# Output-projection weights split during the units, kept in DRAM, and loaded into the buffer that the last input projection empties

## The chip, the cores and the metric

The kernel runs on one core of one Trainium2 chip, in a single launch. The metric is the time of that launch on the device in microseconds; less is better. The kernel before has a median of 2107.25 us over three runs (2106.31 to 2108.01).

## The reference

One decoder layer on `x` of 2048 positions by 1024 channels, all in float32:

```python
h = rmsnorm(x, norm_mix)
x_lru, g_lru, v_cm, g_cm = split(h @ w_in, 4)          # 512 columns each
c = causal_depthwise_conv(x_lru, conv4_w, conv4_b)     # width 4
y_lru = rg_lru(c, gate weights and biases, lambda) * gelu(g_lru)
d = causal_depthwise_conv(v_cm * sigmoid(g_cm), dw31_w, dw31_b)   # width 31
y_cm = silu(layernorm(d, cm_ln_g, cm_ln_b))
y = concat(rmsnorm(y_lru, out_norm_lru), rmsnorm(y_cm, out_norm_cm))
x = x + y @ w_out                                      # the output projection
h = rmsnorm(x, norm_ffn)
x = x + (silu(h @ w_gate) * (h @ w_up)) @ w_down       # 1024 -> 2816 -> 1024
return rmsnorm(x, norm_final)
```

`rg_lru` makes two block-diagonal gate products of `c`, two sigmoids, an exponential and a square root, and a linear recurrence over the positions.

## The kernel before

**Precision.** Each float32 product is made of three passes of TensorE on operands split in two: a high part, rounded by a copy of ScalarE (ACT), and a low part, the remainder, subtracted by GpSimd (POOL) or VectorE (DVE). So `product` (L1710) issues three matmuls per chunk of 128 rows: high by high, high by low, low by high.

**Order of the work.** The five engines' programs and SyncE's DMA queue (SP) are written out by hand, each a fixed sequence; semaphores tie them together. All DMAs are issued by SP, in its program's order. There is no planner.

**The units.** Two halves of 1024 positions by four column groups give eight units `u`, each with two input projections `project(2u)` and `project(2u+1)` of 96 matmuls (L1800). A projection fills four PSUM banks: two tiles of 512 positions (`st`) by two column blocks (`e`). In `pair` (L1721) the loops run over `st`, `e`, then the eight chunks `k`. ACT copies the banks out (`evacuate`, L949) and frees them: for an odd projection the copy into `xl`, a GeLU, a second copy into `xl`, then the first terms of the short convolution and a second GeLU. POOL sums the short convolution (`short_sums`), makes the recurrence's input (`scan_input`) and then `c_lo`, which the gate products need. DVE runs the 31 taps of the long convolution (`conv31`, L1495), with other work put in at numbered taps: the recurrence of the unit before (`scan`, tap 22, or 11 in the last unit). The normalised input `h_hi`, `h_lo` of the current half lies in one 64 KB buffer. In unit 3 the second half's rows of `x` are normalised and transposed between the other steps of ACT, DVE and TensorE (`x_std`, `x_norm`, `turn_x`, `x_hi`, `x_lo`).

**The norms.** The first 512 positions (m = 0) of the two groups are loaded back from DRAM and normalised during units 5 to 7; `norm_swish(0)` on ACT is in unit 7, and SP stores its result (`store_swish`). The positions m = 1 to 3 follow later. For m = 2 and 3 the steps (mean, variance, sums) are put between output rows by `NORM_STEP`, and the y rows 8 and 12 can only be loaded once the swish of their m is stored.

**The output rows.** Sixteen rows `w` of 128 positions, each four products (two groups of four chunks by two column halves) of 12 matmuls. A row needs its y in high and low part (`load_y` on SP, `y_split` on ACT, `y_lo_part` on POOL), the split weights `wo_hi`, `wo_lo`, and its four banks free (`add_row` on DVE adds them to the residual). Then `row_std` (ACT) and `hn` (DVE; two buffers) give the row's normalised form, TensorE transposes it behind the next row (`turn_h2`, L1863), ACT copies the transposes (`h2_copy`) and SP stores them for the feed-forward part.

**The weights of the output projection before the change.** `wo_hi` and `wo_lo` lie in the buffer of `h_hi` and `h_lo`, so they are written only after the last input projection. `load_w_out` (L428) loads them in four pairs of rows through the two buffers of the input weights, `w_out_hi` (L1114) scales and rounds them on ACT, `w_out_lo` (L1466) subtracts on DVE at taps 12, 14, 17 and 19 of the last unit's convolution. TensorE waits for them once ahead of each group of row 0:

```python
if w == 0:
    pe.wait_ge(s_wlo, PPAIRS + WOQ // 2 * (group + 1))
```

After the last projection TensorE does the column sums of m = 0, the last unit's gate products, the mean of m = 1, row 0, then sums and variance of m = 1, and row 1.

## Time and profile before

| what | value |
|---|---|
| median of 3 runs | 2107.25 us |
| profiled execution: its own time | 2107.95 us |
| its span, first to last instruction | 2106.2 us |
| TensorE busy | 1975.9 us, 94% |
| VectorE busy | 1155.1 us, 55% |
| ScalarE busy | 783.4 us, 37% |
| GpSimd busy | 1063.9 us, 51% |
| mean granted TensorE clock | 0.975 |
| chain that ended last | PE 72%, DVE 11%, issue 8%, POOL 4% |
| one tap of the long convolution on DVE (232 of them) | 1288 ns |

Times are microseconds from the start of the span unless marked ns. PE is TensorE's matmuls, PEld its weight loads, SPq the DMA queue of SyncE. L12 is line 12 of the kernel. In a row of a timeline the bracket at the end is how long the engine stood idle before the instruction, and who released it. The granted clock is 1.00 at full speed. The page's list of DMA issues gives the median time from issue to landing: 5.0 us for the 1 MB load of `nd` from `d_scr`, 4.3 us for the 0.25 MB load of `y_raw` from `y_scr`.

### The profile page before, as it was taken

Reading aid. Unit: us, or ns where it says so; the run is one execution under the profiler, and the core shown is the slowest. Engines: PE = TensorE matmul, PEld = TensorE weight load, DVE = VectorE, ACT = ScalarE, POOL = GpSimd, SP = SyncE. Lnnn points to the kernel's source line nnn. Section 1 sums busy time; section 2 is a strip of 40 time slices with the busy share of each in tenths; the row PEclk is TensorE's granted clock in tenths of the full one; section 3 lists DMA queues with packets and bytes.
Section 4 is the critical chain, followed back from the end, with each engine's and each line's share of the span. In section 5 each row is a group of like instructions: output and inputs, shape, how many; then the busy total and the mean of one; then the engine's idle time right before and its main releaser. Section 6 shows DMA issues by size and latency. Waiting matters only on the chain.

```text
span 2106.2 us, 23378 instructions
## 1 busy us (share of the span) xinstructions
PE 1975.9 (94%) x8602; PEld 1606.7 (76%) x8602; DVE 1155.1 (55%) x1205; ACT 783.4 (37%) x896; POOL 1063.9 (51%) x384
## 2 busy tenths in 40 slices
PE   6999899969998799999999899999998999999998
PEld 5887787847887677777777677777776888888886
DVE  5999899987546443434335433333341554574556
ACT  6366766674533432323324333232232111232112
POOL 2476559764524555655454445554544353443431
PEclk9999999979999899999999899999999999999999
DMA  5223222156675234323126232231237222252211
GB/s 157 60 71 107 83 92 69 60 200 203 215 243 158 85 114 143 112 90 103 61 70 199 74 97 65 70 105 60 70 101 301 98 100 100 80 199 80 100 59 80
DMA packets 213392, 238.60 MB, mean 113 GB/s; under 512 B 9902, under 2 KB 165550, under 8 KB 210010
## 3 DMA queue, kind: packets, MB, share of 16 engines
q1 hardware_dynamic: 213338, 237.89, 34.5%
q8 instruction: 33, 0.54, 0.1%
q14 instruction: 21, 0.17, 0.0%
HBM read 172.84 MB, written 65.01 MB: 113 GB/s over the span
## 4 chain that ended last, share of the span: by engine, by line
PE 72%; DVE 11%; issue 8%; POOL 4%; ACT 2%; DMA 2%; SPq 1%; DVEq 0%; ACTq 0%; POOLq 0%
PE ps L1716 17%; PE ps L1718 17%; PE ps L1717 17%; PE acc L1716 7%; PE acc L1718 6%; PE acc L1717 6%; DVE t_sum L1571 5%; DVE acc L1532 1%; DVE x L1694 1%; DVE x L1685 1%; PE ps L1741 1%; DVE wo_lo L1471 1%; POOL t_lo L815 1%; DVE gt L1605 1%; ACT p5s L1245 1%
## 5 line engine op out<-in xcount | busy, mean ns | idle before, releaser
L1532 DVE SCALAR_TENSOR_TENSOR acc<-glu,par,acc 128x1024 f32<-128x1024 f32 x232 | 298.9, 1288 | 7.2
L809 POOL TENSOR_TENSOR b_lo<-m_raw,b_hi 128x1536 fp32r<-128x1536 f32 x44 | 155.8, 3542 | 280.5 <-ACT b_hi L1171 280.5
L815 POOL TENSOR_TENSOR t_lo<-t_sum,t_hi 128x2048 fp32r<-128x2048 f32 x44 | 202.5, 4603 | 121.7 <-ACT t_hi L1176 121.7
L1685 DVE TENSOR_TENSOR x<-x,ps 128x512 f32<-128x512 f32 x264 | 179.5, 686 | 118.5 <-PE ps L1718 105.8
L876 POOL TENSOR_TENSOR f_lo<-f_raw,f_hi 128x2048 fp32r<-128x2048 f32 x22 | 102.3, 4648 | 255.2 <-ACT f_hi L1312 255.2
L1716 PE MATMUL ps<-wd_hi,f_hi 128*128 128x512 f32 x528 | 206.6, 391 | 7.6 <-POOL wd_lo L879 7.4
L1716 PE MATMUL ps<-h_hi,w_hi 128*128 128x512 f32 x512 | 203.2, 397 | 4.8 <-POOL w_lo L681 2.5
L1717 PE MATMUL ps<-wd_lo,f_hi 128*128 128x512 f32 x528 | 206.4, 391 | 0.0
L1718 PE MATMUL ps<-wd_hi,f_lo 128*128 128x512 f32 x528 | 206.2, 391 | 0.0
L1717 PE MATMUL ps<-h_lo,w_hi 128*128 128x512 f32 x512 | 200.8, 392 | 0.0
L1718 PE MATMUL ps<-h_hi,w_lo 128*128 128x512 f32 x512 | 200.8, 392 | 0.0
L1716 PE MATMUL ps<-a_hi,t_hi 128*128 128x512 f32 x440 | 172.5, 392 | 8.0 <-POOL t_lo L815 6.8
L1571 DVE TENSOR_TENSOR t_sum<-m_raw 128x512 f32<-128x512 f32 x88 | 63.9, 768 | 204.1 <-PE acc L1718 108.7
L1312 ACT CAST f_hi<-f_raw 128x2048 fp32r<-128x2048 f32 x22 | 42.1, 1913 | 356.3 <-PE ps L1718 356.3
L1717 PE MATMUL ps<-a_lo,t_hi 128*128 128x512 f32 x440 | 172.2, 391 | 0.0
L1718 PE MATMUL ps<-a_hi,t_lo 128*128 128x512 f32 x440 | 172.1, 391 | 0.0
L1571 DVE TENSOR_TENSOR t_sum<-m_raw,t_sum 128x512 f32<-128x512 f32 x88 | 163.4, 1857 | 0.9
L1716 PE MATMUL acc<-a_hi,t_hi 128*128 128x512 f32 x264 | 109.7, 416 | 39.0 <-DVE gt L1605 23.2
L1716 PEld LDWEIGHTS ps<-wd_hi,f_hi 128*128 128x128 f32 x528 | 99.7, 189 | 29.3 <-issue 7.8
L1685 DVE TENSOR_TENSOR x<-x,acc 128x512 f32<-128x512 f32 x88 | 60.0, 687 | 111.2 <-PE acc L1718 111.2
L1221 ACT ACTIVATE gt<-gt 128x512 f32<-128x512 f32 x66 | 41.7, 632 | 213.2 <-DVE gt L1605 103.8
L1716 PE MATMUL ps<-wo_hi,y_hi 128*128 128x512 f32 x256 | 107.8, 421 | 13.7 <-DVE wo_lo L1471 9.9
(208 smaller groups left out, 4623.3 us busy)
## 6 DMA issues: line engine op xcount, KB each, us to landing
m_raw<-in_w_gate SPq DMA_DIRECT2D x88, 256.0 KB, 4.1
m_raw<-in_w_up SPq DMA_DIRECT2D x88, 256.0 KB, 4.1
f_scr<-gt SPq DMA_DIRECT2D x88, 256.0 KB, 2.4
f_raw<-f_scr SPq DMA_DIRECT2D x22, 1024.0 KB, 4.8
wd_raw<-in_w_down SPq DMA_DIRECT2D x22, 1024.0 KB, 5.0
w_raw<-in_w_in SPq DMA_DIRECT2D x32, 512.0 KB, 5.3
xt<-in_x SPq DMA_DIRECT2D x16, 512.0 KB, 4.1
row<-in_x SPq DMA_DIRECT2D x16, 512.0 KB, 4.8
```

The source lines that it names most:

```text
L809: g.tensor_tensor(b_lo[b][:, :, :, :], m_raw[b][:, 0:3], f32(b_hi[b][:, :, :, :]), ALU.subtract).then_inc(s_mlo, 1)
L815: g.tensor_tensor(t_lo[b][:, :, :, :], t_sum[b][:, :, :, :], f32(t_hi[b][:, :, :, :]), ALU.subtract).then_inc(s_mlo, 1)
L876: g.tensor_tensor(f_lo[n][:, :, :], f_raw[n][:, :, :], f32(f_hi[n][:, :, :]), ALU.subtract).then_inc(s_flo, 1)
L1221: a.activation(tile, tile, ACT.Silu).then_inc(s_silu, 1)
L1245: a.copy(p5s[:, :], BANK_Z).then_inc(s_copy, 1)
L1312: a.copy(f_hi[n][:, :, :], f_raw[n][:, :, :]).then_inc(s_fhi, 1)
L1532: ins = v.scalar_tensor_tensor(out=into[:, :], in0=t[:, k:k + HALF], scalar=col(j, R_DW + k), in1=acc[:, :], op0=ALU.mult, op1=ALU.add)
L1571: v.tensor_tensor(into, in0, in1, ALU.subtract).then_inc(s_t, 1)
L1685: v.tensor_tensor(x2[h][t][:, cols], x2[h][t][:, cols], ps[DOWN[bank]], ALU.add).then_inc(s_downf, 1)
L1716: pe.matmul(bank, lhs[0](c), rhs[0](c), start=first, stop=False, skip_group_check=more)
L1717: pe.matmul(bank, lhs[0](c), rhs[1](c), start=False, stop=False, skip_group_check=more)
L1718: mm = pe.matmul(bank, lhs[1](c), rhs[0](c), start=False, stop=last, skip_group_check=more)
```

## The change

The output weights are scaled and split row by row in units 0 to 4: two rows a unit are loaded, scaled and rounded by two passes of ACT, subtracted by POOL, and both parts are stored to a new DRAM tensor `wo_scr`. The last input projection runs with the chunk `k` as its outer loop (`last_pair`), so that `h_hi` and `h_lo` are given up chunk by chunk, and SP loads each finished weight row into the place of its chunk (`place_out_row`). DVE's `w_out_lo` and ACT's `w_out_hi` are gone. The stores and loads around the last unit are put in another order: the swish of m = 0, then y rows 0 and 1, come between the weight rows; ACT makes `y_split(0)` and `y_split(1)` ahead of its copies of the last pair, POOL's `y_lo_part(0)` and `(1)` come inside the last unit. On TensorE the mean of m = 1 moves between the two groups of row 0, the last gate products between the two groups of row 1, the sums and variance of m = 1 behind row 1; the transposes of rows 0 to 2 all come behind row 3. DVE's scan moves from tap 11 to 16, its centring from 16 to 20, row 0 from 24 to 25, and row 1 and the scaling are put at taps 28 and 29. `NORM_STEP` is one row later for both m. A few load semaphores further on are merged.

The diff, cut to its core:

```diff
         SCAN_AT, CENTRE_AT, LATE_AT = 22, 16, 27
-        W_OUT_AT = (12, 14, 17, 19)
-        CENTRE_AT_LAST, ROW0_AT = 16, 24
+        CENTRE_AT_LAST, ROW0_AT, ROW1_AT, SCALE_AT_LAST = 20, 25, 28, 29
...
         X_LO_AT = (9, 10, 11, 12, 14, 15, 16, 17)
-        SCAN_AT_LAST = 11
-        NORM_STEP = {2: 2, 3: 5}
+        SCAN_AT_LAST = 16
+        NORM_STEP = {2: 3, 3: 6}
@@ -348,7 +356,7 @@
         def yb(w):
-            return w % 2 + 2 * (w // TPH)
+            return 4 if w == 1 else w % 2 + 2 * (w // TPH)
@@ -425,19 +433,32 @@
...
                     sp_.wait_ge(s_yst[s], 16 * n // 2)
-            def load_w_out(n):
-                q = PPAIRS + n
-                sp_.wait_ge(s_wlo, q - 1)
-                for e in range(2):
-                    sp_.dma_start(w_raw[q % 2][:, e].rearrange("p k c -> p (k c)"),
-                                  w_out_r[:, 2 * n + e]).then_inc(s_w[q % 2], 16)
+            def load_out_row(k):
+                if k == 0:
+                    sp_.wait_ge(s_part, 1)
+                else:
+                    sp_.wait_ge(s_wost, 32 * k)
+                sp_.dma_start(wo_raw[:, :], w_out_r[:, k]).then_inc(s_wold, 16)
+            def store_out_row(k):
+                sp_.wait_ge(s_wohi, k + 1)
+                sp_.dma_start(wo_scr[0, k], wo_high[:, :]).then_inc(s_wost, 16)
+                sp_.wait_ge(s_wolo, k + 1)
+                sp_.dma_start(wo_scr[1, k], wo_low[:, :]).then_inc(s_wost, 16)
+            def place_out_row(k):
+                if k < KD - 1:
+                    sp_.wait_ge(s_krow, k + 1)
+                else:
+                    sp_.wait_ge(s_pair[3], PPAIRS)
+                sp_.dma_start(f32(wo_hi[:, k]), wo_scr[0, k]).then_inc(s_wo[k // NJ], 16)
+                sp_.dma_start(f32(wo_lo[:, k]), wo_scr[1, k]).then_inc(s_wo[k // NJ], 16)
@@ -479,25 +500,42 @@
...
             for u in range(UNITS):
+                if 1 <= u <= NJ:
+                    store_out_row(2 * u - 2)
+                    load_out_row(2 * u - 1)
...
                         load_x(g)
-                    load_raw(2 * u + 5)
                 elif u == UNITS - 1:
+                    store_d(u - 1)
+                    for k in range(KD):
+                        if k == 2:
+                            store_swish(0)
+                        if k == 4:
+                            sp_.wait_ge(s_yswst[0], 16)
+                            load_y(0)
+                            load_y(1)
+                        place_out_row(k)
...
                     load_norm(1)
-                    store_swish(0)
-                    sp_.wait_ge(s_yswst[0], 16)
-                    load_y(0)
+                    store_y(u - 1)
...
                     load_raw(2 * u + 4)
+                if u == 0:
+                    load_out_row(0)
+                elif u < NJ:
+                    store_out_row(2 * u - 1)
+                    load_out_row(2 * u)
+                elif u == NJ:
+                    store_out_row(2 * u - 1)
+                if u < UNITS - 1:
...
                         load_x(g)
-                if u >= 1:
+                if 1 <= u < UNITS - 1:
@@ -505,23 +543,24 @@
...
                     load_norm(0)
-            load_raw(PPAIRS + 2)
-            load_raw(PPAIRS + 3)
-            sp_.wait_ge(s_aux_done[1], AUX_USES)
-            load_y(1)
...
             load_y(2)
+            sp_.wait_ge(s_conv4, UNITS)
+            load_residual(3)
+            sp_.wait_ge(s_aux_done[1], AUX_USES)
...
             store_d(UNITS - 1)
-            store_y(UNITS - 1)
-            load_residual(3)
-            units_stored(UNITS)
-            load_norm(2)
...
             sp_.wait_ge(s_yswst[1], 16)
+            load_y(4)
+            load_y(5)
+            store_y(UNITS - 1)
+            units_stored(UNITS)
+            sp_.wait_ge(s_out[3], 2)
+            load_norm(2)
@@ -529,7 +568,9 @@
...
                         sp_.wait_ge(s_rm1, m + 1)
-                if 2 <= w < NT - 2:
+                if w == TPH - 1:
+                    load_y(w + 1)
+                if 4 <= w < NT - 2 and w != TPH - 2:
...
+            def y_lo_part(w):
+                pool.wait_ge(s_yhi, w + 1)
+                g.tensor_tensor(y_lo[yb(w)][:, :, :], y_raw[yb(w)][:, :, :], f32(y_hi[yb(w)][:, :, :]),
+                                ALU.subtract).then_inc(s_ylo, 1)
+            def out_row_lo(k):
+                pool.wait_ge(s_wohi, k + 1)
+                g.tensor_tensor(wo_low[:, :].bitcast(F32R), wo_raw[:, :], wo_high[:, :], ALU.subtract).then_inc(s_wolo, 1)
@@ -764,6 +817,8 @@
...
                     decay_square(u - 1)
+                if 1 <= u <= NJ:
+                    out_row_lo(2 * u - 1)
@@ -773,29 +828,27 @@
...
                     gated(u + 1)
+                if u < NJ:
+                    out_row_lo(2 * u)
+                if u == UNITS - 1:
+                    y_lo_part(0)
+                    y_lo_part(1)
...
                     output(u - 1)
-            def y_lo_part(w):
-                pool.wait_ge(s_yhi, w + 1)
-                g.tensor_tensor(y_lo[yb(w)][:, :, :], y_raw[yb(w)][:, :, :], f32(y_hi[yb(w)][:, :, :]),
-                                ALU.subtract).then_inc(s_ylo, 1)
+            fold(1, "var")
             gated_input(UNITS - 1)
-            pool.wait_ge(s_yst[0], 16 * UNITS // 2)
-            y_lo_part(0)
...
             decay_square(UNITS - 1)
-            y_lo_part(1)
+            y_lo_part(2)
             scan_input(UNITS - 1)
-            fold(1, "var")
-            y_lo_part(2)
+            y_lo_part(3)
...
             fold(1, "cm")
-            for w in range(3, NT):
+            for w in range(4, NT):
...
                 for m, first in NORM_STEP.items():
-                    if w == {2: 3, 3: 5}[m]:
+                    if w == {2: 4, 3: 6}[m]:
...
+            def out_row_hi(k):
+                act.wait_ge(s_wold, 16 * (k + 1))
+                if k == 0:
+                    act.wait_ge(s_parc, 2)
+                else:
+                    act.wait_ge(s_wost, 32 * k)
+                step(a.activation(wo_raw[:, :], wo_raw[:, :], ACT.Copy, scale=w_out_gain(k)))
+                a.copy(wo_high[:, :].bitcast(F32R), wo_raw[:, :]).then_inc(s_wohi, 1)
+            def y_split(w):
+                act.wait_ge(s_yl[w % 2], 32 * (w // 2 + 1))
+                if w >= 2:
+                    act.wait_ge(s_out[3], w - 1)
+                a.copy(y_hi[yb(w)][:, :, :], y_raw[yb(w)][:, :, :]).then_inc(s_yhi, 1)
@@ -1072,8 +1141,15 @@
...
                         x_std(g)
+                if 1 <= u <= NJ:
+                    out_row_hi(2 * u - 1)
...
                     norm_swish(0)
+                if u == UNITS - 1:
+                    two_minus(u - 1)
+                    root(u - 1)
+                    y_split(0)
+                    y_split(1)
...
-                if u >= 1:
+                if 1 <= u < UNITS - 1:
@@ -1095,13 +1171,15 @@
...
                     x_hi(TPH + 6)
-                if u >= 1:
+                if 1 <= u < UNITS - 1:
...
                 c_split(u)
+                if u < NJ:
+                    out_row_hi(2 * u)
@@ -1111,45 +1189,19 @@
...
                     norm_rms_cm(0, 6)
-            def w_out_hi(n):
-                q = PPAIRS + n
-                act.wait_ge(s_w[q % 2], 32 * (q // 2 + 1))
-                if n == 0:
-                    act.wait_ge(s_pair[3], PPAIRS)
-                for e in range(2):
-                    ins = a.activation(wo_hi[:, 2 * n + e], w_raw[q % 2][:, e].rearrange("p k c -> p (k c)"),
-                                       ACT.Copy, scale=w_out_gain(2 * n + e))
-                ins.then_inc(s_whi, 1)
-            def y_split(w):
-                act.wait_ge(s_yl[w % 2], 32 * (w // 2 + 1))
-                if w >= 2:
-                    act.wait_ge(s_out[3], w - 1)
-                a.copy(y_hi[yb(w)][:, :, :], y_raw[yb(w)][:, :, :]).then_inc(s_yhi, 1)
-            w_out_hi(0)
-            w_out_hi(1)
+            squares_lru(1)
+            squares_cm(1)
             gates(UNITS - 1)
-            act.wait_ge(s_fin, UNITS - 1)
-            y_split(0)
             gate_functions(UNITS - 1)
-            w_out_hi(2)
+            y_split(2)
             two_minus(UNITS - 1)
-            w_out_hi(3)
-            squares_lru(1)
-            y_split(1)
-            squares_cm(1)
-            root(UNITS - 1)
-            y_split(2)
...
             norm_std(1, 6)
+            y_split(3)
+            root(UNITS - 1)
             def h2_copy(w):
-                if w == 0:
-                    act.wait_ge(s_wlo, PPAIRS + WOQ)
-                elif w >= 2:
+                if w >= 2:
@@ -1178,7 +1230,7 @@
...
                     norm_swish(1)
-                if 2 <= w < NT - 1:
+                if 3 <= w < NT - 1:
@@ -1191,14 +1243,17 @@
...
                         norm_rms_cm(m, 5)
-                if w == 3:
+                if w == NORM_STEP[2] + 1:
...
                     row_std(w)
-                if w >= 1 and w < NT - 1:
+                if 3 <= w < NT - 1:
...
                     row_std(w)
+                if w == 2:
+                    h2_copy(0)
+                    h2_copy(1)
@@ -1514,8 +1559,10 @@
...
                         norm_centre(1, 6)
-                    if u == UNITS - 1 and place in W_OUT_AT:
-                        w_out_lo(W_OUT_AT.index(place))
+                    if u == UNITS - 1 and place == ROW1_AT:
+                        add_row(1)
+                    if u == UNITS - 1 and place == SCALE_AT_LAST:
+                        norm_scale(1)
@@ -1571,10 +1618,8 @@
...
             for w in range(NT):
-                if w:
+                if w >= 2:
                     add_row(w)
-                if w == 0:
-                    norm_scale(1)
@@ -1824,7 +1869,31 @@
...
                         turn_x((h + 1) * TPH + TURN_FIRST[st, e, k])
-                pair(w_hi[q % 2], w_lo[q % 2], h_hi, h_lo, q if q else None, tiles if r == 0 else None, turn)
+                if q == PPAIRS - 1:
+                    last_pair(q)
+                else:
+                    pair(w_hi[q % 2], w_lo[q % 2], h_hi, h_lo, q if q else None, tiles if r == 0 else None, turn)
+            def last_pair(q):
+                whi, wlo = w_hi[q % 2], w_lo[q % 2]
+                for b in range(4):
+                    pe.wait_ge(s_free[b], q)
+                for k in range(KD):
+                    for st in range(NS):
+                        cols = slice(st * TILE, (st + 1) * TILE)
+                        for e in range(2):
+                            if (st, e, k) == (1, 1, 0):
+                                gates_tile(q // 2 - 1, 1)
+                            mm = product(ps[2 * st + e],
+                                         (lambda k: whi[:, e, k], lambda k: wlo[:, e, k]),
+                                         (lambda k: h_hi[:, k, cols], lambda k: h_lo[:, k, cols]),
+                                         [k], start=k == 0, stop=k == KD - 1)
+                            if k == KD - 1:
+                                mm.then_inc(s_pair[2 * st + e], 1)
+                            elif (st, e) == (1, 1):
+                                mm.then_inc(s_krow, 1)
...
             norm_sums_cm(0, 6)
-            gates_ready(UNITS - 1)
-            for st in range(NS):
-                gates_tile(UNITS - 1, st)
+            def last_gates():
+                gates_ready(UNITS - 1)
+                for st in range(NS):
+                    gates_tile(UNITS - 1, st)
@@ -1872,8 +1943,6 @@
...
                     mm.then_inc(s_tr[b], 1)
-            free_aux(0, AUX_USES)
@@ -1902,8 +1971,14 @@
...
                         norm_steps(w)
+                    if group and w == 0:
+                        pe.wait_ge(s_rsts, 1)
+                        norm_mean(1, 6)
+                    if group and w == 1:
+                        pe.wait_ge(s_dc, 2)
+                        last_gates()
                     if w == 0:
-                        pe.wait_ge(s_wlo, PPAIRS + WOQ // 2 * (group + 1))
+                        pe.wait_ge(s_wo[group], 2 * 16 * NJ)
@@ -1913,12 +1988,15 @@
...
                                 range(group * NJ, (group + 1) * NJ)).then_inc(s_out[e], 1)
-                if w == 0:
+                if w == 1:
...
                     norm_sums_lru(1, 7)
-                    pe.wait_ge(s_dc, 2)
+                    free_aux(0, AUX_USES)
                     norm_var(1, 6)
-                if 1 <= w < NT - 1:
+                if w == 3:
+                    turn_h2(0)
+                    turn_h2(1)
+                if 3 <= w < NT - 1:
@@ -603,19 +644,21 @@
...
                         sp_.wait_ge(s_pr[n], MH)
+                        if n >= 3:
+                            sp_.wait_ge(s_ald[n % 3], 16 * (n // 3))
...
                         sp_.dma_start(a_raw[n][:, :, :], hs_scr[n - 2] if source is None else source
-                                      ).then_inc(s_ald[n], 16)
+                                      ).then_inc(s_ald[n % 3], 16)
...
             def chunks_hi(j, n, count, f_free, wd_free):
-                act.wait_ge(s_fld[n], 16 * count)
+                act.wait_ge(s_dld[n], 32 * count)
...
                 a.copy(f_hi[n][:, :, :], f_raw[n][:, :, :]).then_inc(s_fhi, 1)
-                act.wait_ge(s_wdld[n], 16 * count)
+                act.wait_ge(s_dld[n], 32 * count)
...
```

## Rows read from the trace of the kernel before

**Rows 1.** Waits between 420 and 525 us: engine, line, releaser: total us, times, longest

```profile
PE ps L1716 <- DVE wo_lo L1471: 9.9, 2, 5.8
PE ps L1716 <- POOL c_lo L771: 8.1, 1, 8.1
```

**Rows 2.** Busy time by stretch: length, then PE, PEld, DVE, ACT, POOL; clock, DMA share, GB/s

```profile
426.80:453.20 26.40, 12.83 (x51) 8.73 (x50) 17.13 (x9) 21.63 (x24) 20.54 (x9) 0.73 0.63 218
453.20:521.60 68.40, 60.04 (x260) 48.50 (x261) 54.73 (x49) 33.19 (x39) 31.85 (x15) 0.88 0.61 201
```

**Rows 3.** Timeline of PE, last projection to output row 4: start, us, engine, instruction, idle before

```profile
403.48 0.39 PE L1716 MATMUL ps<-h_hi,w_hi 128*128 128x512 f32 x1
...
406.88 0.39 PE L1716 MATMUL ps<-c_hi,gw_hi 128*128 128x512 f32 x1
...
426.60 3.62 PE L1775 MATMUL ps<-mean_w,nsq 128*128 128x1 f32 x32
...
445.37 3.79 PE L1767 MATMUL ps<-nd,mean_w 128*128 128x512 f32 x8
...
453.26 0.76 PE L1716 MATMUL ps<-wo_hi,y_hi 128*128 128x512 f32 x1 [4.11 <-DVE wo_lo L1471]
...
461.49 0.40 PE L1718 MATMUL ps<-wo_hi,y_lo 128*128 128x512 f32 x1
...
521.61 0.47 PE L1716 MATMUL ps<-wo_hi,y_hi 128*128 128x512 f32 x1
```

**Rows 4.** Timeline of ACT in unit 7: gate functions, swish, copies of the last pair

```profile
409.02 1.14 ACT L1027 ACTIVATE su<-uw,rate 128x1024 f32<-128x1024 f32 x1
...
415.03 2.94 ACT L944 ACTIVATE nd<-nd,par 128x512 f32<-128x512 f32 x4
...
420.40 1.28 ACT L976 ACT_TABLE_LOAD   x1
...
423.23 0.58 ACT L963 COPY xl<-ps 128x512 f32<-128x512 f32 x1
```

**Rows 5.** Timeline of the DMA queue: two loads, the swish's store, the load after it

```profile
426.79 0.37 SPq L414 DMA_DIRECT2D nd<-d_scr  x1
...
427.75 0.51 SPq L420 DMA_DIRECT2D d_scr<-nd  x1
438.42 0.36 SPq L447 DMA_DIRECT2D y_raw<-y_scr  x1
```

**Rows 6.** Timelines of DVE and POOL: unit 6's last tap, c_lo, the scan

```profile
410.18 1.28 DVE L1532 SCALAR_TENSOR_TENSOR dst<-glu,par,acc 128x1024 f32<-128x1024 f32 x1
...
435.97 2.35 POOL L771 TENSOR_TENSOR c_lo<-cv,c_hi 128x1024 fp32r<-128x1024 f32 x1
...
436.04 4.43 DVE L1460 TENSOR_TENSOR_SCAN cv<-uw,hl,su 128x1024 f32<-128x1024 f32 x1 [9.87 <-POOL su L742]
```

**Rows 7.** ACT's weight rounding (ns min/median/max, when), and unit 3 on ACT and PE

```profile
L1121 ACT ACTIVATE wo_hi<-w_raw,par x8: 1132/1137/1152, 434.8 to 459.0; 128x1024 fp32r<-128x1024 f32 x8
...
217.66 1.06 ACT L906 ACTIVATE junk<-xt 128x1024 bf16<-128x1024 f32 x1 [2.08 <-DMA xt<-in_x]
...
232.97 1.94 PE L1741 MATMUL ps<-ident,xt 128*128 128x128 f32 x8 [4.28 <-issue]
```

**Rows 8.** Output rows 5 to 8: PE's turns, the swish's store, y(8) on ACT

```profile
546.26 1.04 PE L1872 MATMUL ps<-ident,hn 128*128 128x128 f32 x8
...
550.94 1.07 SPq L420 DMA_DIRECT2D d_scr<-nd  x1
...
559.96 1.03 PE L1872 MATMUL ps<-ident,hn 128*128 128x128 f32 x8
...
563.26 1.06 ACT L1129 CAST y_hi<-y_raw 128x1024 fp32r<-128x1024 f32 x1 [0.17 <-DMA y_raw<-d_scr]
```

**Rows 9.** PE's row 13: its start behind a wait, and the turn after it

```profile
638.42 0.79 PE L1716 MATMUL ps<-wo_hi,y_hi 128*128 128x512 f32 x1 [3.76 <-POOL y_lo L781]
...
651.94 1.04 PE L1872 MATMUL ps<-ident,hn 128*128 128x128 f32 x8
```

47 lines of the change are left out of this document (22 added, 25 removed).

## The prediction

> **What bounds the kernel now.** I read the page first (TensorE, here PE, is busy 94% of the span, so only its gaps can be won), then PE's waits by stage, then the timeline of each engine around the gaps. The change works on one gap: the handoff from the last input projection to the output rows. PE's waits there [rows 1] are 8.1 us for c_lo (POOL) and 9.9 us in two pieces for wo_lo (DVE), the last split of the output weights. The two stretches [rows 2] say what that costs beside the waits: 12.83 us busy in 26.4, granted clock 0.73, and 0.88 in the stretch after, so matmuls behind a gap run at the lower of the two levels (1.2 GHz). Instants from PE's timeline [rows 3]: last projection done at 426.6, row 0 starts at 453.26, row 4 at 521.61. I reckon in the instants of before and add at the end what the earlier units cost.
>
> **Term A, the units: +2.2 us.** Per output-weight row the change puts two ACT passes (1.14 as before, and a cast, 2.2 together by the L1121 row), one POOL subtraction (2.4, as c_lo) and three 0.5 MB transfers into units 0 to 4; ACT gets 18 us and POOL 19 us of work. In most units ACT waits for PE for several microseconds, POOL too, and the transfers find an idle queue: nothing. The exception is unit 3, where ACT feeds the transposes of the second half of x, and PE waits 4.28 us behind that chain [rows 7]; between 203 and 231 us ACT's one long wait, 2.08, is for an x row whose load itself waits for a transpose. Row 5's two passes stand in the middle of it. Ends: nothing, or 5 (two passes, and ACT waiting for the row to land, whose load SP issues only after row 4 is stored). I take the two passes. If ACT had no row there, PE would start everything after 233 us that much earlier.
>
> **Term B, the handoff: +10.3 us by the start of row 4.** Three edits act together: the last pair runs k outermost, so all four banks end at 426.8 (before, two of them half way); ACT does y_split(0) and y_split(1) *before* it copies these banks; both wait for y rows to land, and these come after the store of the swish.
>
> When do the y rows land? The swish ended at 417.97 [rows 4]; the second gate tile now comes after 9 instead of 15 matmuls of 0.227 us (403.48 to 406.88, [rows 3]), so 1.4 earlier: 416.6. SP queues the store of d at 411.5 (DVE's last tap, [rows 6]), weight rows 0 and 1 (2.1 MB), the swish (1 MB), rows 2 and 3, waits for the swish, then issues the y loads. Price of the queue: three transfers of 1 MB issued from 426.79 on had landed at 438.42 [rows 5]; one alone takes 5.0 by the issue list of the page, so each further megabyte adds 3.3. Ahead of and with the swish are 3.5 MB: 5.0 + 2.5 x 3.3 = 13.3, so 424.8; four issues, 426.5; behind them rows 2 and 3 and the y rows themselves, 3 MB: 434.6 by that price, 432.5 at the faster 4 KB packets of weight rows. With the second split of 1.06 ACT is free at T0 = 434.5; ends 430 and 440.
>
> The Trainium skill, "DMA: Bandwidth & Descriptors", section "Queues, rings and completion order", says that each DMA engine takes descriptors in ring order. The three transfers above agree (11.6 us for what takes 5.0 alone). By the rule T0 is as above; were the y rows independent of the weight rows ahead of them, they would take the 4.3 us of their own issue row and T0 would be 431.5, 3 us less in the sum.
>
> From T0: copy 0.58, table load 1.28 [rows 4], a GeLU as short as the copy, 0.6, so the second xl copy, at 423.23 before, starts at 437.0. From that copy to the end of c_lo took 15.1 (435.97 + 2.35, [rows 6]); POOL's program keeps the order, and y_lo(0), 2.4, now comes behind: row 0 at 454.4, against 453.26. The weights are no longer late (rows 4 to 7 land about 447), but the gap stays, because another chain ends it.
>
> Row 0: first half 8.6 (453.26 to 461.7, much of it slow): 463.0; the channel mean, 3.79 at the slow level [rows 3], 2.1 at full: 465.1; second half 24 x 0.227: 470.6. DVE: scan input at T0 + 2.5 + 12.7 = 449.7, scan 4.43 [rows 6], four taps of 1.29 (the page's largest DVE group): at 459.3 it stands before the centring and waits for the mean; centring 2.3, five taps, then add_row(0) frees the first bank at 474.7. Row 1 therefore waits 4.1. Its first half is 5.5 + 2.2 (slow start): 482.4. Gates: tile 0 1.4; ACT's table load and sigmoid (1.28 + 0.69) hold up tile 1 until 485.1; second half ends at 492.0. The sums for the norm (3.62 for the 32 column products, [rows 3], and 1.0) now come after it: 496.6. Row 2 needs y_lo(2), which POOL does after decay and decay_square of the last unit: gates read 487.3, gate functions 4.7 (409.02 to the swish's table load, [rows 4]), POOL 2.4, ACT 1.1, POOL 2.4 and 2.4: 500.5, 3.9 later than PE. A row behind a wait of 3.76 took 13.5 [rows 9]; so row 2 ends at 513.9, row 3 (48 x 0.227) at 524.9.
>
> Then a new bubble. hn has two buffers, and DVE's hn(2) must wait for turn 0, which now stands behind row 3; add_row(3) and the banks of row 4 are queued behind hn(2). On ACT h2_copy(0) and (1) stand before y_split(4), so y_split(4) waits for PE's end of row 3, two turns (0.8 each) and two copies, about 3.0; split 1.06, POOL up to 2.8: row 4 starts 7.0 after row 3, at 531.9. Against 521.61 that is +10.3. Ends: +3 (T0 at 428) and +17 (T0 440).
>
> **Term C, the rows: +11.3 us.** Row 4 now also carries the column sums and a mean that row 3 carried (1.8), and its start runs slow (1.0, between nothing and the 2.5 of [rows 9]). Row 8: NORM_STEP is one row later, so the store of the third swish and the loads of y(8) leave SP one row later, while row 8 stays where it is. Before, PE's turn that starts row 6 was at 546.26, the store left at 550.94, y(8) was cast from 563.26 to 564.3 after a wait for the transfer, and the row's end was at 559.96 [rows 8]; with POOL's 2.4 y(8) is ready 20.5 after the turn. In the new order the same stretch starts with row 7's turn, and only row 7 (13.7, as 546.26 to 559.96, same norm steps) and a turn of 0.8 lie beside it: a wait of 6.0, and 2.5 of slow matmuls behind it as in [rows 9] (13.5 against 11.0). Ends: 0, if the store finds an empty queue, and 12. y(12) has two rows of time; y(13) waits as before.
>
> Removed work that pays nothing: DVE's weight split and ACT's part of it lay on the handoff's chain, but the new chain above replaces it. The merged semaphores of the down and second-half loads add waits on transfers issued long before their use; 0, at most 1.
>
> **Sum.** 2.2 + 10.3 + 11.3 = +23.8. The profiled execution took 2107.95 us (span 2106.2, 1.75 around it), 0.7 above the median 2107.25: 2131.0.
>
> **The rivals.** (1) The y rows land before the projection ends, T0 = 428: 6.5 less, 2124.5. For: the queue is idle until 411.5. Against: the swish isn't ready before 416.6, and two landings come after it. (2) y(8) comes in time: 8.5 less, 2122.5. For: SP has one load less before it. Against: the wait for the transfer in [rows 8], with a row more of time. (3) The other side, faster: PE alone sets the pace from the first moment its banks are read. Earliest row 0 is 426.8 + 2.5 + 15.1 + 2.4 = 446.8; without waits for DVE's add and POOL's y_lo(2) row 4 would start at 512, 9.6 early; with y(8) in time the sum is 2.2 - 9.6 + 2.8, 2103. It decides if the y rows land by 425 and POOL and DVE take rows 0 to 2 out of the way. For: 15 us of splitting leave DVE's last unit, which is where PE's longest handoff wait ended. Against: the scan, the centring and the gates stand in program order behind the copies. (4) Worse: T0 at 440 and unit 3 at 5 us: 2141. (5) The change moves the work and nothing else, 2107: needs gains that equal losses by accident.
>
> **How the numbers follow.** Forecast (2126 to 2136) 0.42, (1) 0.15, (2) 0.12, (3) 0.15, (4) 0.11, (5) 0.05. A difference under 0.2% (4 us) can't be told from none here. Faster 0.15, same 0.05, slower 0.80. The range 2107 to 2140 takes in (1), (2), (5) and a handoff that PE alone sets with the wait at row 8 kept; it leaves out (3) and about half of (4).
>
> **What would show it.** A right: PE's longest wait for a transpose of x in unit 3 about 6.5 instead of 4.28, and the end of the last projection near 429. B right: ACT's split of y(0) waits for the transfer past that end, its copies of the last pair begin some 8 us after it, row 0 starts no earlier than before, PE waits at row 1 for DVE's row add, at row 2 for y_lo, and after row 3 for hn or y_lo. C right: a wait of about 6 us for y_lo at row 8. Wrong: copies of the last pair that begin at once, row 4 earlier than 521.6, or no wait at row 8; each takes its term out.

## The result, and the profile after

The changed kernel has a median of 2140.52 us over four runs (2137.44 to 2140.68), against 2107.63 for the kernel before, timed with it: a ratio of 1.0158 (95% interval 1.0142 to 1.0175), 33 us slower. The profiled execution is the one of 2137.44, span 2135.6, which is 29.4 us longer than the span before.

PE's timeline in the changed kernel first. Its rows answer [rows 3], [rows 7 to 9], and each bracket is the idle time before the instruction and its releaser. The first line is the start of unit 7's projections, the seven others are the first matmuls of rows 0, 1, 2, 3, 4, 8 and 13.

```profile
360.18 0.50 PE L1761 MATMUL ps<-h_hi,w_hi 128*128 128x512 f32 x1 [3.38 <-POOL w_lo L724]
...
462.91 0.77 PE L1761 MATMUL ps<-wo_hi,y_hi 128*128 128x512 f32 x1 [27.79 <-POOL y_lo L799]
...
484.13 0.47 PE L1761 MATMUL ps<-wo_hi,y_hi 128*128 128x512 f32 x1 [4.41 <-DVE row L1536]
...
508.36 0.79 PE L1761 MATMUL ps<-wo_hi,y_hi 128*128 128x512 f32 x1 [3.83 <-POOL y_lo L799]
...
525.21 0.47 PE L1761 MATMUL ps<-wo_hi,y_hi 128*128 128x512 f32 x1 [3.96 <-DVE row L1536]
...
544.32 0.50 PE L1761 MATMUL ps<-wo_hi,y_hi 128*128 128x512 f32 x1 [2.70 <-POOL y_lo L799]
...
602.96 0.80 PE L1761 MATMUL ps<-wo_hi,y_hi 128*128 128x512 f32 x1 [4.67 <-POOL y_lo L799]
...
672.86 0.80 PE L1761 MATMUL ps<-wo_hi,y_hi 128*128 128x512 f32 x1 [5.62 <-POOL y_lo L799]
```

The waits for wo_lo (9.9 us in [rows 1]) are gone, as the change says; one wait of 27.8 for y_lo and a string of short ones stand in their place. In one table, with the instants of before (rows 0 and 4 from [rows 3], the others from the same timeline; a row's start leaves the turn before it out):

| instant | before | after | difference |
|---|---|---|---|
| unit 7's first matmul | 353.89 | 360.18 | +6.3 |
| end of the last projection | 426.6 | 431.5 | +4.9 |
| row 0 | 453.26 | 462.91 | +9.7 |
| row 4 | 521.61 | 544.32 | +22.7 |
| row 8 | 573.43 | 602.96 | +29.5 |
| row 15 | 664.53 | 697.89 | +33.4 |
| end of the span | 2106.2 | 2135.6 | +29.4 |

Between row 15 and the end only a few load semaphores of the program differ, yet 4 us come back, and between unit 7's start and the projection's end 1.4. Where they come back PE's granted clock was higher in this execution. In unit 7 it was 1.00, where the kernel before shows 0.98; the kernel of experiment 6, whose units are the same, shows 0.96 there and takes 73.9 us for the same matmuls instead of 71.3. Behind row 15 the difference is still 33.0 at 780 us, and 2.5 us return in one place: behind a wait of 2.85 us for a_lo, which both kernels have, PE ran the next 120 matmuls at 1.00, in the kernel before at 0.90. Busy time by stretch, the columns being the length, then PE, PEld, DVE, ACT, POOL, the clock, DMA share and GB/s; first the changed kernel, last the stretch of the kernel before that answers the fourth line.

```profile
360.20:431.50 71.30, 71.30 (x317) 58.79 (x317) 69.57 (x50) 43.95 (x49) 54.76 (x25) 1.00 0.30 104
431.50:462.90 31.40, 3.62 (x33) 3.56 (x32) 15.26 (x10) 14.46 (x16) 16.17 (x7) 0.59 0.77 283
462.90:544.30 81.40, 65.65 (x270) 51.09 (x270) 47.30 (x41) 32.98 (x41) 34.43 (x15) 0.89 0.40 133
1212.70:1241.88 29.18, 27.79 (x120) 22.37 (x120) 12.98 (x13) 6.94 (x8) 15.84 (x6) 1.00 0.15 49
...
1180.24:1211.88 31.64, 30.66 (x120) 24.46 (x120) 12.56 (x13) 7.03 (x8) 15.85 (x6) 0.90 0.13 46
```

So the loss is read at row 15, where it is 33.4, close to the median's 32.9. The second and third lines answer [rows 2]: the gap is 31.4 us instead of 26.4, and only 3.6 us of it are PE's work where 12.8 were; what the change moved out of the gap it now does in the rows, whose stretch grew from 68.4 to 81.4.

Who sets row 0 is seen in the timelines of ACT and POOL in the changed kernel:

```profile
438.24 1.04 ACT L1115 CAST y_hi<-y_raw 128x1024 fp32r<-128x1024 f32 x1 [9.21 <-DMA y_raw<-d_scr]
439.98 1.04 ACT L1115 CAST y_hi<-y_raw 128x1024 fp32r<-128x1024 f32 x1 [0.70 <-DMA y_raw<-d_scr]
440.93 0.58 ACT L1016 COPY xl<-ps 128x512 f32<-128x512 f32 x1
...
456.02 2.35 POOL L826 TENSOR_TENSOR c_lo<-cv,c_hi 128x1024 fp32r<-128x1024 f32 x1
458.33 4.33 POOL L799 TENSOR_TENSOR y_lo<-y_raw,y_hi 128x1024 fp32r<-128x1024 f32 x1
```

ACT idles 9.2 us for the y rows with the finished banks of the last pair queued behind the two splits; 17.4 us after the first copy c_lo is done, and y_lo behind it.

### The profile page after: what moved, and what is told of

Its sections match the earlier page's. It is cut to its first block, busy times and chain, and to the rows that moved or that the text cites. A ratio compares the mean times of both kernels' runs of the same rounds, so it can differ in the third digit from the quotient of the medians.

```text
span 2135.6 us, 23429 instructions
## 1 busy us (share of the span) xinstructions
PE 1970.0 (92%) x8602; PEld 1601.4 (75%) x8602; DVE 1150.5 (54%) x1197; ACT 793.0 (37%) x905; POOL 1086.6 (51%) x392
## 4 chain that ended last, share of the span: by engine, by line
PE 66%; DVE 10%; issue 9%; POOL 5%; ACT 4%; DMA 4%; SPq 2%; DVEq 0%; ACTq 0%; POOLq 0%
PE ps L1761 16%; PE ps L1763 15%; PE ps L1762 15%; PE acc L1761 6%; PE acc L1762 6%; PE acc L1763 6%; DVE t_sum L1618 5%; DMA d_scr<-nd 1%; DVE x L1739 1%; PE ps L1786 1%; DVE x L1730 1%; POOL w_lo L724 1%; DMA y_raw<-d_scr 1%; POOL t_lo L868 1%; DVE gt L1650 1%
```

## The experiments

Every ratio is against the kernel before, timed in the same session. Instants are of the profiled execution. The intervals of the single repairs overlap that of the changed kernel (1.0142 to 1.0175), so what each one gives back is read from the instants. Five kernels with the units of the changed one (it and experiments 6 to 9) start unit 7 between 360.1 and 361.1, so less than 1 us there says nothing.

**1. Weight rows out of unit 3.** The weight rows are spread over units 0, 1, 2 (two each), the end of 3 and the start of 4. One of the places, cut:

```diff
-                if 1 <= u <= NJ:
-                    out_row_hi(2 * u - 1)
+                if u in EARLY:                  # {0: 0, 1: 2, 2: 4, 4: 7}
+                    out_row_hi(EARLY[u])        # and likewise LATE = {0: 1, 1: 3, 2: 5, 3: 6}
...
```

> The weight rows are spread over units 0, 1, 2 (two each), the end of 3 and the start of 4, so that none stands in unit 3's chain of x. Theory: the 4.9 us by which the last projection ends later come from that chain (on ACT 2.2 for the two passes and 1.8 of waiting for the row to land, on POOL a 3.35 us subtraction ahead of the short sums, which ACT's last product then waits 2.1 for). The projection then ends near 426.6 instead of 431.5, PE's longest wait for a turn of x is near 4.3 instead of 6.5, and the kernel is 5 us faster than the changed one (ratio 1.0135). Rival, the forecast's price: only the two passes count, 2.2 us, projection ends near 429.3. Rival, the loads and SP's waits of all units cost: no change.

2137.49 us, ratio 1.0155 (1.0139 to 1.0172): in the time no gain can be told, and unit 7 starts 2.3 us earlier than in the changed kernel, near the 2.2 of the first rival and not the 5 of the theory. PE's timeline of this kernel, two turns of x in unit 3 and unit 7's start:

```profile
209.86 1.94 PE L1785 MATMUL ps<-ident,xt 128*128 128x128 f32 x8 [3.93 <-issue]
...
235.53 1.94 PE L1785 MATMUL ps<-ident,xt 128*128 128x128 f32 x8 [4.35 <-issue]
...
357.86 0.52 PE L1760 MATMUL ps<-h_hi,w_hi 128*128 128x512 f32 x1 [3.39 <-POOL w_lo L723]
```

The wait at the second turn is back at before's 4.3 [rows 7], but the first turn of the unit still waits 3.9, where it waited 2.1 before. Something ahead of unit 3 is late.

**2. POOL's share of the first rows taken away.** After the first experiment the suspect was POOL's subtraction, which stands ahead of the short sums and the scan's input in each of units 1 to 4. It is made on 8 of 1024 columns, so the low parts of four weight rows are left out; the diff is cut:

```diff
...
+                if k in (1, 3, 5, 7):
+                    g.tensor_tensor(wo_raw[:, 0:8], wo_raw[:, 0:8], wo_high[:, 0:8], ALU.subtract).then_inc(s_wolo, 1)
...
```

> In units 1 to 4 POOL's subtraction for the unit's first weight row is made on 8 of 1024 columns (rows 1, 3, 5, 7 of the low weights are then not computed); every wait, load, store and place is as in the changed kernel. Theory: these four subtractions of 2.4 to 3.4 us, ahead of the short sums, are more than half of what the units lose: DVE's wait for the scan input in unit 2 falls from 5.2 to near 3 and ACT's wait for the short sums in unit 3 goes, so unit 7, which starts at 360.2 (353.9 before), starts near 357. Rival: ACT's waits for the row's landing (4.9 in unit 2, 1.8 in 3, 6.4 in 4) hold up the chain by themselves, and unit 7 still starts at 359 or later.

2135.3 us, ratio 1.0136 (1.0119 to 1.0153). Unit 7's start in PE's timeline of this kernel:

```profile
355.58 0.79 PE L1764 MATMUL ps<-h_hi,w_hi 128*128 128x512 f32 x1 [2.71 <-POOL w_lo L724]
```

Of 6.3 us four subtractions are 4.6, more than expected, although ACT's waits for rows to land stay (11.7 us here). Their way to PE is seen in the timelines of the changed kernel: ACT's, POOL's and DVE's in unit 2, then ACT's, POOL's and PE's in unit 3:

```profile
160.92 1.15 ACT L1108 ACTIVATE wo_raw<-wo_raw,par 128x1024 f32<-128x1024 f32 x1 [4.90 <-DMA wo_raw<-in_w_out]
...
171.38 2.42 POOL L773 TENSOR_TENSOR cv<-cv,prod 128x1024 f32<-128x1024 f32 x1
...
181.16 4.52 DVE L1515 TENSOR_TENSOR_SCAN cv<-uw,su 128x1024 f32<-128x1024 f32 x1 [5.24 <-POOL su L785]
...
209.43 1.15 ACT L1108 ACTIVATE wo_raw<-wo_raw,par 128x1024 f32<-128x1024 f32 x1 [1.80 <-DMA wo_raw<-in_w_out]
...
230.01 3.35 POOL L805 TENSOR_TENSOR wo_low<-wo_raw,wo_high 128x1024 fp32r<-128x1024 f32 x1
...
235.69 1.15 ACT L1057 ACTIVATE prod<-xl,par 128x1024 f32<-128x1024 f32 x1 [2.15 <-POOL cv L773]
...
238.14 1.94 PE L1786 MATMUL ps<-ident,xt 128*128 128x128 f32 x8 [6.53 <-issue]
```

DVE's scan in unit 2 waits 5.2 for POOL, 1.2 before; DVE, 93% busy between 113 and 200 us in the kernel before, doesn't catch up before its taps carry the first normalised row of x. Without the subtractions the scan still waits 3.5 us, so POOL's work is only a part of this delay; the rest comes from ACT, which waits 4.9 us for a weight row to land and then makes two passes, all ahead of the product that POOL's short sums need. In the kernel before POOL stood idle for that product in unit 2, at the very place where the subtraction was put:

```profile
168.16 2.40 POOL L730 TENSOR_TENSOR cv<-cv,prod 128x1024 f32<-128x1024 f32 x1 [4.96 <-ACT prod L1004]
```

In the changed kernel POOL has no idle time left there, and its sums start 3.2 us later. In unit 3 the same subtraction holds up ACT's last product by 2.15.

**3. All passes on weight rows taken away**, ACT's too (they are made on 8 columns, so the weights are not split), with every load, store and wait kept.

> All passes on weight rows, ACT's two and POOL's one, are made on 8 columns (the weights of the output projection are then not split); the loads, stores, waits and places stay. Theory: the engines' work is what the units lose, and unit 7 starts within 1 us of 353.9. Rival: what is lost is waiting, the row's landing ahead of ACT's copies and SP's order of the loads, and unit 7 starts at 356 or later even without the work.

2135.41 us, ratio 1.0136 (1.012 to 1.0153); unit 7 starts at 354.76, 0.9 late, and the scan of unit 2 waits 0.8 us. The theory holds: what the units lose is the work, not the transfers by themselves (ACT still waits 3.2 us for a row in unit 2).

**4. POOL's first row later.** The same subtraction moved behind the unit's second weight split, alone and together with experiment 1:

> Only POOL's order is changed: in units 1 to 4 the subtraction of the first weight row stands behind the unit's second weight split instead of ahead of its short sums. ACT, DVE, SP and the rows of each unit are as in the changed kernel. Theory: these 2.4 us ahead of the short sums delay the input of the scan, DVE (over 90% busy there) waits 5.2 us for it in unit 2 where it waited 1.15, so its taps and the first normalised row of x are late, and in unit 3 ACT waits 2.1 for the short sums. Without them DVE's wait falls under 2, PE's first wait for a turn in unit 3 falls from 4.1 to near 2.1, and unit 7's first projection, which starts at 360.2 in the changed kernel and at 353.9 in the kernel before, starts near 356.5; 3 to 4 us to the end. Rival: the place doesn't matter, POOL's work only moves its wait to the next unit's gated input: unit 7 starts at 360, no change.

> Both edits to the units: no weight row in unit 3's chain of x, and POOL's first row of a unit behind its second weight split. Theory: together they take the whole of the units' loss back, unit 7 starts within 1 us of 353.9, total 6 us faster than the changed kernel (ratio near 1.0125). Rival: SP's loads and ACT's passes still cost, unit 7 starts at 356 or later.

2174.77 us (1.0333, 1.0316 to 1.0350) and 2163.29 (1.0277, 1.0259 to 1.0295): much slower, and no theory had it. ACT's waits for weight rows between 60 and 330 us in the first of the two (total, times, longest):

```profile
ACT wo_raw L1108 <- DMA wo_raw<-in_w_out: 68.6, 6, 18.3
```

The same line of the changed kernel has 13.1. A row is a serial chain: load, ACT, POOL, store, and only then the load of the next row into the same buffer. With POOL's step late the second row lands late, ACT waits for it in front of the copies that free PE's banks, and PE waits 24.6 us for these.

**5. POOL's rows where POOL waits anyway**: the first between the two steps of the decay, the second right behind c_lo, rows spread as in 1.

```diff
                     decay(u - 1)
+                    if u in EARLY:
+                        out_row_lo(EARLY[u])
                     decay_square(u - 1)
...
```

> Rows spread over units 0, 1, 2 (two each), 3 and 4 (one each), POOL's first row of a unit between the two steps of the decay, where POOL waits for ACT anyway, its second row right behind c_lo, so that the next row's load is issued some 7 us earlier. Theory: with the serial chain of a row (load, ACT, POOL, store, next load) short, ACT no longer waits for a row to land, the scan's input is in time, and unit 7 starts between 353.9 and 355; 5 to 6 us faster than the changed kernel, ratio near 1.013. Rival: the chain is as long as before, another place only moves the wait, unit 7 at 357 or later.

2134.86 us, ratio 1.0133 (1.0116 to 1.0150); unit 7 starts at 354.80, 0.9 later than in the kernel before. With all the work done the units lose almost nothing; against experiment 1, which has the same spread, the place alone gives 3.1.

**6. The splits of y(0) and y(1) behind the copies of the last pair.**

```diff
-                    y_split(0)
-                    y_split(1)
                 evacuate(u, 0, False)
...
                 evacuate(u, 1, False)
+                if u == UNITS - 1:
+                    y_split(0)
                 short_product(u, 3)
+                if u == UNITS - 1:
+                    y_split(1)
```

> ACT splits y(0) and y(1) behind its copies of the last pair, nothing else. Theory: the copies begin with the projection's end at 431.5 instead of 440.9, c_lo ends near 449 instead of 458.4, row 0 starts near 453.5 instead of 462.9, and the 9.4 us stay to the end (ratio near 1.0115). Rival: the transfers set the handoff (weight rows 4 to 7, the values for the mean of m = 1, all issued after the y rows), and row 0's second group or its mean waits for them: 4 us or less remain by row 4. Rival: y_lo(0) and y_lo(1) still come late on POOL, no gain.

2131.78 us, ratio 1.0132 (1.0115 to 1.0149). Row 0 in PE's timeline of this kernel:

```profile
454.14 0.77 PE L1763 MATMUL ps<-wo_hi,y_hi 128*128 128x512 f32 x1 [16.41 <-POOL y_lo L799]
```

Row 0 starts 8.8 us earlier, although this execution's last projection ends 2.5 later (434.0): 20.1 us behind it instead of 31.4 (28.1 in the kernel of experiment 8, which has the changed order here and a unit 7 of 73.8 us as well). Row 15 keeps 8.0 (689.89). ACT's order, not the transfers, set row 0.

**7. The old order of loops in the last pair**, on top of 6.

> As the run with the splits of y(0) and y(1) behind the copies, and in addition the last pair in the order of loops of the kernel before (chunk innermost), so that two banks are done half way and the weight buffer is given up in the last quarter only. Theory: with k outermost all four banks end together, and the copies of the first half, which lay beside the projection before, come behind it: c_lo ends 5 us earlier with the old loops, and row 0 starts 15 us after the last projection instead of 20. Rival, for the change: the weight rows then start 14 us later and row 0 waits for them, not for y_lo: row 0 at 20 us or more after the projection, nothing gained.

2140.23 us, ratio 1.0162 (1.0145 to 1.0179). Row 0 starts 28.2 us behind the projection, 8 worse than with k outermost: the rival, by way of a wait on ACT. From the timelines of ACT and POOL in this kernel:

```profile
449.60 1.04 ACT L1115 CAST y_hi<-y_raw 128x1024 fp32r<-128x1024 f32 x1 [8.66 <-DMA y_raw<-d_scr]
...
451.83 2.34 POOL L779 TENSOR_TENSOR cv<-cv,prod 128x1024 f32<-128x1024 f32 x1 [7.51 <-ACT prod L1057]
```

With the weight buffer given up at the end only, the swish and the y rows, which SP issues behind the first weight rows, come late too. The loop order is a part of the change that pays.

**8. Row 2 added ahead of hn(0) and hn(1)** on DVE, and **9. the swish stored one step earlier** on SP, each alone:

```diff
+                if w == 0:
+                    add_row(2)
...
-                    if w == first + 4:
+                    if w == first + 3:
                         store_swish(m)
+                    if w == first + 4:
```

> DVE adds row 2 ahead of hn(0) and hn(1) instead of behind them. Theory: row 3 then doesn't wait 3.96 us for its banks, row 3 starts near 521.3 instead of 525.2 and row 4 near 540.3 instead of 544.3; 4 us to the end (ratio 1.014). Rival: row 4 is set by the load and split of y(4) and by POOL, so the 4 us are lost again ahead of row 4: no change in the time.

> SP stores the swish of m = 2 and 3 ahead of the transposed row of the same step, instead of one step later; order on the other engines as in the changed kernel. Theory: the wait of 4.7 us at row 8 comes from the store leaving at 588.2 while the swish is done at 584.0; it leaves 4 us earlier, the wait falls under 1 us and the slow matmuls behind it go, 5 to 6 us in all (ratio near 1.013). Rival: the queue in front of the y rows (stores of two rows) decides, the wait stays above 3 us: no change.

8: 2136.74 us, ratio 1.0148 (1.0130 to 1.0167). Row 3 starts at 521.67 without a wait, row 4 at 539.08, 5.2 earlier; 3.2 of it are left at row 15 (694.67). 9: 2133.7 us, ratio 1.0134 (1.0117 to 1.0151). The store leaves at 585.10 instead of 588.20, the wait at row 8 is 1.7 instead of 4.7, the wait at row 13 is 4.0 instead of 5.6, and from row 4 to row 15 the kernel is 6.9 us shorter, a little more than expected.

**10. Repairs together.** With 1, 4, 6, 8, 9 and y(4) split ahead of the copies of the turns:

> All repairs at once: the units cleared, splits behind the copies, row 2 added ahead of hn(0), y(4) split ahead of the copies of turns 0 and 1 (no run of its own: PE's wait of 2.7 at row 4 goes), swishes stored early. Theory: the losses stand in series and add up: 6 + 9 + 4 + 3 + 5 = 27 us of the 33, so about 2113 against 2107, ratio 1.003, between 1.000 and 1.006. Rival: they overlap, and what one gives back the next wait takes: ratio 1.008 or more.

2139.31 us, ratio 1.0166 (1.0148 to 1.0184), spoilt by the units of experiment 4. Counted from the end of the last projection, row 4 comes 20.5 us earlier than in the changed kernel and row 15 23.8: the repairs behind the units add up. With the units of experiment 5 instead, row 0 added at tap 22, and y(2) split ahead of the last gates on ACT and POOL:

> The reordered units, the splits behind the copies, row 2 added ahead of hn(0), y(4) split ahead of the copies of turns, swishes stored early (these four gave 20 us by row 4 and 24 by the last row in the run with all repairs, counted from the end of the last projection), and two further edits: row 0 added at tap 22 instead of 25, and y(2) split ahead of the last gates on ACT and POOL. Theory: the two take 3 us of the 4.4 that PE waits at row 1 and the 3.8 at row 2; with the units that makes 6 + 24 + 7 of the 33 us and more, so 2100 to 2106, ratio 0.997 to 1.000. Rival: one of the moved steps holds up what stood there, ratio over 1.002.

2105.26 us, ratio 0.9997 (0.9988 to 1.0007): the 33 us are back, and the kernel is as fast as the one before, no faster.

**11. Two loads earlier**, y(6) ahead of the 2 MB of values for m = 3, y(13) ahead of the feed-forward loads; beside it the kernel before with the second of these alone.

```diff
                 if w == 3:
+                    load_y(6)
...
                     sp_.wait_ge(s_out[3], TPH)
+                    load_y(LOAD_AT + 3)
                     for n, a in ((0, "A12"), (1, "A11"), (6, "A22"), (5, "A21")):
```

> As the repaired kernel that equalled the one before (0.9997), with two loads earlier in SP's order: y(6) ahead of the 2 MB of values for m = 3, y(13) ahead of the loads of the feed-forward part. Theory: PE's waits of 2.8 at row 6 and 3.9 at row 13 are transfers queued behind larger ones, and go, with 1 to 2 us of slow matmuls behind each: 8 to 10 us, ratio 0.995 to 0.997, so that the new order of the handoff beats the old. Rival: what was queued ahead is now late itself (values of m = 3, first matrices), ratio 0.998 or more.

> The kernel before, with the load of y(13) ahead of the loads of the feed-forward part, nothing else. Theory: its wait of 3.76 at row 13 goes, with 1 to 2 us of slow matmuls behind it: 4 to 5.5 us, ratio 0.9975 to 0.998. With it the gain of the repaired order (the run beside this one) can be split into what the old order would get as well and what is its own. Rival: the first matrices of the feed-forward part come later by as much, no change.

2094.54 us, ratio 0.9951 (0.9937 to 0.9964), and 2099.35, ratio 0.9973 (0.9964 to 0.9982), from five and eleven runs. In the first, PE's waits for y_lo between 420 and 720 us are row 0's and one of 1.7 at row 8, and the banks cost 2.8 (its waits, total, times, longest):

```profile
PE ps L1770 <- POOL y_lo L801: 17.8, 2, 16.1
...
PE ps L1770 <- DVE row L1543: 2.8, 3, 1.4
```

The kernel of 2094.5 beats both. 0.27% of its gain the old order gets from one moved load; the rest, about 0.2% or 5 us, comes with the new order, its repairs and y(6) loaded in time. Whether the old order would gain from some of these repairs too was not tried.

## Why the prediction was right or wrong

The direction came true, and so did the waits it named at rows 1, 2, 4 and 8; the size did not: 24 us forecast, 33 measured, and the range ended at 2140, half a microsecond under the median. Two steps failed, the price of nothing for most units in term A and, by more, the walk from row 2 to row 4 in term B.

**Term A, 2.2 forecast, 6.3 measured at unit 7's start (4.9 at the projection's end): the first step that failed.** It said that in most units ACT and POOL wait several microseconds and the transfers find an idle queue, so the added work costs nothing outside unit 3. POOL did wait where the work was put, 4.96 us in unit 2, but for ACT, and the same change made ACT late there: it waits 4.90 for a weight row and makes two passes. The idle time was spent before POOL's subtraction came, and DVE's scan paid. Experiment 2 shows 4.6 of the 6.3 in POOL's four subtractions; experiment 3 shows 5.4 with ACT's passes as well. The upper end of the term, 5, held the passes and the landing of the row in unit 3 (1.8 of it was there), but not POOL. PE's wait in unit 3 came out at 6.53, the 6.5 foretold as the sign of A being right, and was no proof: only 2.25 of the loss stand at this wait, 2.0 more at the first turn of the unit, and the projection ended at 431.5, not near 429.

**Term B, 10.3 forecast, 17.8 measured (22.7 less 4.9): the larger miss.** The chain was the right one but for one link, from ACT's splits ahead of the copies to the bubble behind row 3, and experiment 6 confirms its first link. By pieces, each counted from the end of the last projection or the row before: ACT free after 9.4 us, where 7.9 were forecast. By the rule of ring order that I drew from the Trainium skill ("DMA: Bandwidth & Descriptors", "Queues, rings and completion order") the forecast was 434.5, without it 431.5; less the 4.9 of the units the trace has 436.0, nearer to the first; the y rows were issued at 431.35, 426.5 in the instants of before as forecast, so the 1.5 is in their transfer. From there to row 0 22.0, where 19.9 were forecast: y_lo(0) took 4.33, not 2.4 (see the last section). Row 0 to row 1 21.2 against 20.3, with the wait of 4.4 (4.1 forecast); row 1 to row 2 24.2 against 25.8, with 3.8 (3.9). Row 2 to row 4 36.0 against 31.4, and here, the largest single piece, a step was missing: DVE stands with norm_scale, the scan, hn(0) and hn(1) ahead of add_row(2), so row 3 waits 3.96. I had row 3 run without a wait and put DVE's queue only ahead of row 4. Experiment 8 takes that wait away. DVE's timeline in the changed kernel:

```profile
517.65 3.47 DVE L1630 SCALAR_TENSOR_TENSOR hn<-row,rstd,g_row 128x1024 f32<-128x1024 f32 x1
...
521.23 3.17 DVE L1630 SCALAR_TENSOR_TENSOR hn<-row,rstd,g_row 128x1024 f32<-128x1024 f32 x1
524.33 2.71 DVE L1536 SCALAR_TENSOR_TENSOR row<-ps,rms,row 128x512 f32<-128x512 f32 x4
```

**Term C, 11.3 forecast, 10.7 measured (33.4 less 22.7).** The wait at row 8 is 4.7 (6.0 forecast), the slow matmuls behind it 2.1 (2.5), and 1.9 come at row 13, whose wait grew from 3.8 to 5.6, which I had left as before. Rows 4 to 7 take 2.1 more, where 2.8 were forecast for row 4. So the total is near by some luck: row 13 makes up for what the other pieces lack. Experiment 9 shows the cause at row 8: the store of the swish stands behind row 5's transposes on SP, and its place, not NORM_STEP as such, decides.

**Removed work and merged semaphores at nothing:** no line of the changed kernel speaks against it; of the 4 us that come back behind row 15, 2.5 stand where its clock was higher. It wasn't tried by itself.

**The rivals.** Rival (4), the y rows at 440 and 5 us for unit 3, gave the measured time, 2141, at a chance of 0.11, but by luck: in the instants of before the y rows were split by 436.0, and of the 5 us in the units only some 2 came from unit 3, by experiment 1. Its sum is off as well: it counts term B at 17, where 5.5 us of later y rows give 15.8 and a time of 2139. Rivals (1), (2) and (3) fall with their conditions. That PE alone could set the pace, as (3) has it, is borne out in part: in the first kernel of experiment 11 row 4 starts at 509.65, 12 us before [rows 3], but the whole gain over the kernel before is 0.5%, 0.27% of it what the old order gets from a load that has nothing to do with the change.

## What to carry to other kernels

Work put "where an engine waits anyway" costs nothing only as long as that wait is still there after the change: ask whom the engine waited for, and whether the change makes that engine late too. Where an engine works through its program in order, look at who waits for its next instruction, and put the work between two steps that wait for another engine already, as experiment 5 did. A step that waits for a transfer, placed ahead of copies that free banks, makes the transfer's landing the start of everything behind. And where several waits stand in series after a change, each could be repaired alone here, and the gains behind the units added up; a forecast has to walk every row of the bubble, one engine's queue after the other, since the largest missing piece was the one row that I had let run through.

## What the runs showed of the hardware

A two-operand instruction of POOL and one of DVE that reads both operands from SBUF, the memory that these engines share, stretch when they meet. The scan in the changed kernel is the clearest case: 2.35 us alone (at 515.22). From DVE's timeline:

```profile
456.10 4.42 DVE L1515 TENSOR_TENSOR_SCAN cv<-uw,hl,su 128x1024 f32<-128x1024 f32 x1 [15.90 <-POOL su L785]
```

c_lo started 0.08 us before it and ended at 458.37; 2.35 from there is 460.7, and the scan ended at 460.52. y_lo(0) started at 458.33 during the scan and ended at 462.66, 2.1 behind the scan's end, about its own 2.35. Each fits an instruction that stands still until the other is done, not one that runs at half speed. hn(0) above is the same: POOL held an instruction from 517.64 to 520.04, and hn took 3.47 where it takes 1.28 at 538.94. The Trainium skill, "SBUF — State Buffer", section "SBUF: two separate sides", states it so: VectorE, when an instruction has two SBUF inputs, and GpSimd share one pair of ports under an exclusive lock, and the one that comes second blocks for the whole instruction of the other. The trace agrees. It agrees for DVE's taps as well, which kept 1.26 to 1.29 us beside POOL's work (232 of them): they read one tensor from SBUF, and their running sum `acc` lies in PSUM, TensorE's accumulator memory (L184 of the kernel before). In the forecast y_lo(0) stood at 2.4 because a price without its neighbour was taken from [rows 6].
